# Order of work between expert rows, routing and loads in a two-layer diffusion trunk

### What does this kernel compute?

```python
def one_block(xb):
    q = (xb @ p['peer_w_q']).reshape(TOKEN_BLOCK, PEER_HEADS, 2, PEER_HALF)
    s = jnp.einsum('thpd,pnd->thpn', q, p['peer_sub_keys'])
    sv, si = lax.top_k(s, PEER_TOPK)
    cand = (sv[:, :, 0, :, None] + sv[:, :, 1, None, :]).reshape(TOKEN_BLOCK, PEER_HEADS, PEER_TOPK * PEER_TOPK)
    cid = (si[:, :, 0, :, None] * PEER_N_KEYS + si[:, :, 1, None, :]).reshape(...)
    fv, fi = lax.top_k(cand, PEER_TOPK)
    eid = jnp.take_along_axis(cid, fi, -1)
    gate = jax.nn.softmax(fv, -1)
    act = jax.nn.gelu(jnp.einsum('thkd,td->thk', p['peer_u'][eid], xb))
    return jnp.einsum('thk,thkd->td', (gate * act).astype(xb.dtype), p['peer_v'][eid])
```

### What was edited?

Rows of u and v alternate one by one for any number of heads; before, steps with fewer than 8 heads took them in blocks of 16. In the routing, VectorE does a whole piece's choice of experts and then all of the phase's rows, where six groups of rows stood inside the choice before. A share of 4 of the rows is done ahead of the first wait for the bias rows. The queue of loads issues the queries, bias rows and band ahead of the four loads that finish the block before. The first two query weight pieces are loaded once the output projection is done, ahead of the normalisation, and the sub-keys once the new x is written.

```diff
-def row_order(heads, turn):
+def row_order(heads):
...
-        order += u[:turn] + v[:turn]
-        u, v = u[turn:], v[turn:]
+        order += u[:1] + v[:1]
+        u, v = u[1:], v[1:]
...
-        self.order = row_order(heads, 1 if heads == PH else TOPK)
+        self.order = row_order(heads)
...
+            OPENING = 4
...
-                    experts_sync(sp, E)
-
...
                         lay(band[:, :], a["c_band"][:, ds(NLAT * P - b * P, lat)], x_loaded)
+                    experts_sync(sp, E)
...
+                    def queries_in(c):
+                        lay(w_q[c].rearrange("p k n -> p (k n)"), a["w_q"][L, c, :, :], piece_in[c])
+
+                    sp.wait_ge(y_done, 1)
+                    for c in range(Q_BUFS):
+                        queries_in(c)
                     sp.wait_ge(xnew_done, 1)
+                    lay(skT, a["skT"][L, :, :, :], piece_in[Q_PIECES])
                     sp.dma_start(of_block(x_dram, b), xs[:, :]).then_inc(stored, 16)
-
-                    sp.wait_ge(x2_done, 1)
-                    for c in range(Q_PIECES):
-                        if c >= Q_BUFS:
-
-                            sp.wait_ge(q_done, c - Q_BUFS + 1)
-                        lay(w_q[c].rearrange("p k n -> p (k n)"), a["w_q"][L, c, :, :], piece_in[c])
-                        if c == 0:
-                            lay(skT, a["skT"][L, :, :, :], piece_in[Q_PIECES])
+                    for c in range(Q_BUFS, Q_PIECES):
+                        sp.wait_ge(q_done, c - Q_BUFS + 1)
+                        queries_in(c)
...
+                    rows(OPENING)
                     if not context:
                         dve.wait_ge(x_loaded, 32)
...
-                        route(i, [at0 + (at1 - at0) * (n + 1) // 7 for n in range(6)])
+                        route(i, [at0] * 6)
                         rows(at1)
```

### What does the profiler show before the change?

One profiled execution on the slowest core, in us unless ns is written; L12 is line 12 of the kernel. 1 busy time (PEld: TensorE's weight loads), 2 busy tenths in 40 slices (PEclk: granted clock), 3 DMA queues, 4 the chain that ended last, 5 costly groups with the idle time before them and its releaser, 6 DMA issues. The chain is left out here.

```text
span 5053.8 us, 34944 instructions
## 1 busy us (share of the span) xinstructions
PE 2979.7 (59%) x9560; PEld 1574.9 (31%) x9560; DVE 3487.5 (69%) x7207; ACT 637.6 (13%) x1587; POOL 2853.1 (56%) x2857
## 2 busy tenths in 40 slices
PE   7647765466366456656555677645654653655454
PEld 1333343234133223412232334423332331332111
DVE  1265576787787968763668556578796877879775
ACT  0101121120021011100110011102101201211000
POOL 1126644476567657653654565446765765775775
PEclk8778867688678778878777787777786886887676
DMA  8457788799899999988897868869998998998998
GB/s 330 167 204 251 242 324 321 291 377 402 301 404 383 335 369 377 378 337 350 341 369 255 302 243 322 312 213 408 369 358 349 378 389 310 397 382 307 387 406 332
DMA packets 431201, 1676.99 MB, mean 332 GB/s; under 512 B 52160, under 2 KB 60416, under 8 KB 418928
## 3 DMA queue, kind: packets, MB, share of 16 engines
q0 software_dynamic: 370528, 1353.39, 70.7%
q1 hardware_dynamic: 60480, 321.37, 16.2%
HBM read 1653.47 MB, written 27.39 MB: 333 GB/s over the span
## 5 line engine op out<-in xcount | busy, mean ns | idle before, releaser
L569 PE MATMUL ps<-ring,diag 128*128 128x512 f32 x1456 | 844.8, 725 | 721.0 <-ACT diag L543 657.3
L499 POOL DMA_INDIRECT ring<-in_peer_u,eid_s x728 | 784.3, 1077 | 488.7 <-DVE dots L601 239.0
L499 POOL DMA_INDIRECT ring<-in_peer_v,eid_s x728 | 754.2, 1036 | 525.3 <-PE ps L569 241.5
L601 DVE CUSTOM_DVE_ANT_0 W<-W,ps 128x1024 f32<-128x1024 f32 x552 | 660.4, 1215 | 117.7 <-DMA W<-in_peer_u,eid_s 114.5
L569 PE MATMUL ps<-W,diag 128*128 128x512 f32 x1104 | 596.5, 677 | 243.1 <-DMA W<-in_peer_v,eid_s 150.9
L601 DVE CUSTOM_DVE_ANT_0 ring<-ring,ps 128x1024 f32<-128x1024 f32 x552 | 660.1, 1216 | 107.5 <-DMA ring<-in_peer_u,eid_s 103.6
L499 POOL DMA_INDIRECT W<-in_peer_v,eid_s x552 | 558.2, 1011 | 256.8 <-issue 129.8
L499 POOL DMA_INDIRECT W<-in_peer_u,eid_s x552 | 568.2, 1029 | 219.8 <-issue 125.8
L569 PEld LDWEIGHTS ps<-ring,diag 128*128 128x128 f32 x1456 | 317.0, 231 | 1151.4 <-issue 998.6
L611 DVE SCALAR_TENSOR_TENSOR acc<-ring,wsel,acc 128x1024 f32<-128x1024 f32 x364 | 474.5, 1304 | 76.0 <-DMA ring<-in_peer_v,eid_s 44.0
L611 DVE SCALAR_TENSOR_TENSOR acc<-W,wsel,acc 128x1024 f32<-128x1024 f32 x276 | 354.9, 1286 | 44.8 <-DMA W<-in_peer_v,eid_s 21.4
(11 more groups left out here) (223 smaller groups left out, 3294.9 us busy)
## 6 DMA issues: line engine op xcount, KB each, us to landing
W<-in_w_q SPq DMA_DIRECT2D x40, 2048.0 KB
W<-in_w_ada SPq DMA_DIRECT2D x24, 2048.0 KB
W<-in_w_out SPq DMA_DIRECT2D x10, 4096.0 KB, 31.1
W<-in_w_in SPq DMA_DIRECT2D x16, 2048.0 KB, 10.9
ring<-in_peer_u,eid_s POOLq DMA_INDIRECT x728, 8.5
ring<-in_peer_v,eid_s POOLq DMA_INDIRECT x728, 6.5
toep<-mod_rows SPq DMA_DIRECT2D x20, 512.0 KB, 8.9
aux<-mod_rows SPq DMA_DIRECT2D x19, 512.0 KB, 10.8
```

The lines of the kernel that those rows point to most:

```text
L499: pool.indirect_dma_start(slot(E, r), None, a["peer_u"] if kind == "u" else a["peer_v"], bass.IndirectOffsetOnAxis(ap=eid_s[:, h % 4, k:k ...
L569: last = pe.matmul(acc_ps[:, c * 512:(c + 1) * 512], diag[:, (E.by_pe[r] - 1) % DIAGS, :], slot(E, r)[:, c * 512:(c + 1) * 512], start=Fal ...
L601: dve.tensor_tensor_reduce(out=slot(E, r), in0=slot(E, r), in1=x2, scale=1.0, scalar=0.0, op0=ALU.mult, op1=ALU.add, accum_out=dots[:, h % ...
```

### How fast was the old version?

| quantity | value |
|---|---|
| median of 3 runs | 5068.12 us |
| the profiled execution's own time | 5055.66 us |
| its span | 5053.8 us |
| TensorE matmul busy | 2979.7 us (59%) |
| VectorE busy | 3487.5 us (69%) |
| ScalarE busy | 637.6 us (13%) |
| GpSimd busy | 2853.1 us (56%) |
| moved over the span | 1676.99 MB, mean 332 GB/s |

### What did the forecast say?

Transfers were taken to bound most of each 8-head attention step, VectorE only the routing toward its end. The terms 20 + 30 + 15 - 25 = 40 us gained gave 5028 us, range 4975 to 5085.

### Did it help?

The edit cost 0.75% of the run time.

The changed kernel takes 5101.5 us (median of 6 runs, 5096.6 to 5117.87), the kernel before 5067.74 us beside it. The ratio is 1.0075, with a 95% interval of 1.0058 to 1.0091: slower by about 38 us (34 us by the medians), where 40 us of gain were forecast. The profiled execution has a span of 5103.1 us.

What follows compares the result with a forecast made beforehand.

Steps and rivals of the forecast that it cites:

- The other parts: Everything but the choice of experts: 20 us from band waits, 30 from sooner query weights, 15 from alternating rows, all gains.
- Alternating rows in the steps with 2, 4 and 5 heads: Steps not held by transfers throughout: 15 us of gain, a guess without a row.
- The earlier loads and the opening rows: Step starts: shorter band wait, 10 us in each of six steps, a third kept: 20 us; sooner query weights: 30 us.
- transfers already set the pace there: 8-head attention steps: DMA share 1.00 at 390 GB/s, only 24 of 414 GB/s to spare for the transfers that follow.
- The choice in one go: Routing: 15 us choice without a free slot on VectorE, later weights for TensorE, longer waits for scores: 25 us lost.
- put at 4 us in each of six steps: Routing of 8-head steps: growth of waits for scores such as the 4.05 us, 25 us lost in all.
- 16 slots hold about 20 us of transfers, so it mostly fits: Routing: during the 15 us choice no slot comes free, but transfers already held in slots mostly cover it.
- the way to a slower kernel that the prediction named: One-go choice empties the gather queue in four pieces of six steps, 3 us each; earlier loads return nothing: about 5130 us.

### Why was the prediction wrong?

The main cause of the loss is the choice of experts in one go: alone in the kernel before it took 5159.6 us against 5062.6 us (97 us slower), and with the rows put back inside the choice the changed kernel took 4996.9 us instead of 5101.5 us. All the other parts together made it 66 us faster. The prediction saw both sides and mis-sized one term.

- **The other parts: forecast 65 us of gain, measured 66 us (45 to 80 by the interval).** That the sum held is luck, as two misses cancel. Alternating rows in the steps with 2, 4 and 5 heads was guessed at 15 us and measured at 24 to 31 us. The earlier loads and the opening rows were forecast at 50 us and measured at 34 to 38 us; of these, loading the query weights later again, in the changed kernel, cost 17 us, where 30 us were forecast. The prediction warned that transfers already set the pace there, and the trace shows it: the wait for the band fell from 201.5 to 3.5 us, but VectorE's wait for u rows in one set of slots rose from 193.9 to 337.4 us.
- **The choice in one go: forecast 25 us of loss, measured 97 to 105 us.** This is the term that failed. The length of a choice was right (15 us), and so was the way of the loss: TensorE gets the next head's weights later, and waits for scores grow. The step that failed is their size, put at 4 us in each of six steps. VectorE's waits for scores rose by 70 us with one go alone (169.0 to 239.0 us), and by 71 us in the changed kernel against the same with the rows inside (144.5 to 215.7 us). The other 27 to 34 us are not traced to single waits.
- **One wait was counted where there are two.** TensorE adds v rows in the order of its program, and a piece's scores stand behind some of them. When a head ends in that stretch, those rows need weights that VectorE makes only after the choice and some rows behind it. In the step read, with 8 heads, such a row stood 16.98 us instead of 8.08 us, and the second piece waited 8.2 us for its scores instead of 4.05 us, which is the forecast's 4 us. But the fourth piece now waited as well, 2.7 us.
- **It was counted for too few steps.** The prediction counted the six steps with 8 heads, and these have 46 of the 70 us; three other routings with rows beside them have 23. With one go alone, the step with 4 heads read in the trace became 11 us longer (302.2 to 313.4 us), and one with 8 heads 10 us (426.3 to 435.9 us).
- **That late scores are the way is shown by moving them.** With the scores computed right behind their queries, ahead of those rows, the kernel with the choice in one go took 4927.1 us, and with the rows inside the choice 4928.0 us: no difference. VectorE's waits for scores fell from 215.7 to 48.3 us.

The step "16 slots hold about 20 us of transfers, so it mostly fits" did not hold either. In the second choice of the step read, 8.2 us of waiting and 15 us of choice made 23 us in which VectorE released no slot. GpSimd stood 16.35 us for one, the transfers ended some 13 us after VectorE's last release, nothing moved for 12 us, and TensorE's next v row waited 10.81 us for its gather. In the third choice, with no wait in front of it, next to nothing moved for 5 us. So the way to a slower kernel that the prediction named, a gather queue that empties in the choices, is seen in the trace. By itself a short gap did not cost the time: with scores ahead a gap of 5 us remained in the third choice, and one go cost nothing that was measured. The long gap came with the late scores: between the second and the third piece the DMA share was 0.55 with them and 0.96 with scores ahead. How the loss divides between rows that wait for the next head's weights and rows that wait for a late gather stays open: both were taken away together.

What to do about such a gap is what the Trainium skill says in "Perfetto Trace Analysis", section Optimization Strategy: find the gaps on the engine in question, find what it is waiting for, and make that dependency start sooner or complete faster. The trace and the runs here agree: the gap ahead of MAX8, VectorE's first instruction of a choice, led to ScalarE's copy, to TensorE's scores and to the row ahead of them, and starting the scores sooner took 174 us off.

### What carries over to other kernels?

Work moved together on one engine is not free because the engine's own sum is unchanged: ask which other engines wait for it in the middle, and what stands behind those waits in their programs. Add up the stretches without a release, the wait in front included, and compare them with the transfers that are still to come, not with all the buffers: here 16 slots left some 13 us of transfers, where 20 us had been counted. Then ask whether anyone waits at the end of the gap, as one of 5 us cost nothing that was measured here. Put the short work that another engine will wait for ahead of work that itself can stall.

### What did the runs show of the hardware?

Loads issued sooner slowed the gathers in the same stretch. In the 8-head step read, the time from the output projection to the modulated x was 31.1 us with the 4 MB of query weights loaded in it and 21.3 us with them loaded behind it, while the start of the routing, counted from the output projection, moved by less than 1 us. With the early loads VectorE waited 10.9 us for gathered rows in that stretch:

```profile
1580.76 1.28 DVE L611 SCALAR_TENSOR_TENSOR acc<-W,wsel,acc 128x1024 f32<-128x1024 f32 x1 [2.78 <-DMA W<-in_peer_v,eid_s]
...
1586.82 1.22 DVE L601 CUSTOM_DVE_ANT_0 W<-W,ps 128x1024 f32<-128x1024 f32 x1 [4.78 <-DMA W<-in_peer_u,eid_s]
...
1591.84 1.22 DVE L601 CUSTOM_DVE_ANT_0 W<-W,ps 128x1024 f32<-128x1024 f32 x1 [2.02 <-DMA W<-in_peer_u,eid_s]
...
1597.07 1.22 DVE L601 CUSTOM_DVE_ANT_0 ring<-ring,ps 128x1024 f32<-128x1024 f32 x1 [1.35 <-DMA ring<-in_peer_u,eid_s]
```

With the loads behind it, one wait of 1.02 us was left:

```profile
1597.36 1.22 DVE L601 CUSTOM_DVE_ANT_0 ring<-ring,ps 128x1024 f32<-128x1024 f32 x1 [1.02 <-DMA ring<-in_peer_u,eid_s]
```

Busy time of that stretch in the changed kernel:

```profile
1573.00:1605.00 32.00, 7.83 (x14) 2.69 (x12) 20.55 (x28) 0.62 (x2) 20.62 (x22) 0.63 1.02 415
```

The DMA share (the columns end with it and the GB/s) is 1.02 at 415 GB/s, with gathers issued by GpSimd and loads issued by SyncE. The Trainium skill states in "DMA: Bandwidth & Descriptors", section Issuing engines are not separate DMA queues, that transfers run on the same 16 engines whichever engine issues them, and interleave. The 10 us by which x came later agree with that.
